# Turning the sampled tokens' key pages with ordinary matmuls by the identity

### Which function is being tuned?

```python
logits = jnp.einsum("bqkgd,bkqjsd->bkgqjs", qc, kg).astype(jnp.float32) * SCALE + bias      # selected
...
logits = jnp.einsum("bnqkgd,bntkd->bkgnqt", q, k).astype(jnp.float32) * SCALE + bias        # window
```

### Which lines change?

In `turn_keys` the transpose instruction is replaced by an ordinary matmul whose stationary operand is the page and whose moving operand is the 128x128 identity. Both compute page-transposed times identity into the same PSUM columns. There are 96 such instructions (24 units of four pages). Nothing else of the kernel is changed; all other transposes stay as they are.

```diff
@@ -1053,7 +1053,7 @@
                 if n >= 2:
                     pe.wait_ge(N.keys_ev, n - 1)
                 for x in range(4):
-                    last = tr(bank[2 + n % 2][:, P * x:P * x + P], kv[:, seq % KVS, P * x:P * x + P])
+                    last = mm(bank[2 + n % 2][:, P * x:P * x + P], kv[:, seq % KVS, P * x:P * x + P], ident, start=True, stop=True)
                     if x == 0 and n:
                         last.then_inc(kv_free[(seq - 1) % KVS], 1)
                 last.then_inc(N.keys_tr, 1)
```

### What did one profiled run look like?

One profiled execution on the slowest core, in us unless ns is written; L12 is line 12 of the kernel. 1 busy time (PEld: TensorE's weight loads), 2 busy tenths in 40 slices (PEclk: granted clock), 3 DMA queues, 4 the chain that ended last, 5 costly groups with the idle time before them and its releaser, 6 DMA issues.

```text
span 1183.2 us, 21097 instructions
## 1 busy us (share of the span) xinstructions
PE 1021.8 (86%) x8404; PEld 749.6 (63%) x8404; DVE 422.6 (36%) x901; ACT 248.6 (21%) x538; POOL 137.3 (12%) x180
## 2 busy tenths in 40 slices
PE   4867999965788867898999999974789799999998
PEld 2646633332244644576888888854578588878886
DVE  0344028888242537125994200047711300000000
ACT  2244021111043425212023320041110211100001
POOL 1100000011024210000111111011121011111110
PEclk9789999986897558798999999997889899999999
DMA  9883647999976491308644343454264334543440
GB/s 324 307 295 109 212 142 265 389 338 328 376 247 204 123 363 56 87 2 226 193 138 144 129 133 133 142 178 145 88 177 142 107 110 145 159 154 126 159 142 37
DMA packets 105580, 215.12 MB, mean 182 GB/s; under 512 B 20560, under 2 KB 53136, under 8 KB 105401
## 3 DMA queue, kind: packets, MB, share of 16 engines
q0 software_dynamic: 40160, 153.20, 38.2%
q1 hardware_dynamic: 63434, 57.81, 15.5%
q10 hardware_dynamic: 1904, 2.94, 0.7%
HBM read 210.63 MB, written 7.48 MB: 184 GB/s over the span
## 4 chain that ended last, share of the span: by engine, by line
PE 67%; DMA 10%; DVE 8%; SPq 7%; issue 6%; ACT 2%; DVEq 0%; POOL 0%; ACTq 0%; POOLq 0%
PE psum L1239 19%; PE psum L1230 18%; PE psum L1455 5%; DMA sb_arena<-in_cache_moba_kv 5%; PE psum L649 4%; SPq L378 3%; PE psum L797 3%; SPq L429 3%; PE psum L1214 3%; DVE sb_sq L2014 2%; DVE sb_sq L2018 2%; PE psum L833 2%; DMA sb_ring<-in_mlp_w 2%; PE psum L708 2%; DMA sb_ring<-in_attn_ada_w 1%
## 5 line engine op out<-in xcount | busy, mean ns | idle before, releaser
L1230 PE MATMUL psum<-sb_hT,sb_ring 128*128 128x264 f32 x1024 | 233.7, 392 | 13.4 <-ACT sb_hT L1504 6.8
L1239 PE MATMUL psum<-sb_arena,sb_ring 128*128 128x264 f32 x1024 | 229.1, 386 | 2.6 <-DVE sb_arena L2264 2.4
L1230 PEld LDWEIGHTS psum<-sb_hT,sb_ring 128*128 128x128 f32 x1024 | 197.2, 193 | 48.1 <-issue 6.8
L1239 PEld LDWEIGHTS psum<-sb_arena,sb_ring 128*128 128x128 f32 x1024 | 194.2, 190 | 36.3 <-issue 3.2
L649 PE MATMUL psum<-sb_cst,sb_arena 128*128 128x128 f32 (+3 forms) x451 | 85.4, 333 | 32.4 <-DVE sb_arena L2047 8.6
L649 PEld LDWEIGHTS psum<-sb_cst,sb_arena 128*128 128x128 f32 (+3 forms) x451 | 60.1, 167 | 51.5 <-issue 25.0
L2271 DVE SCALAR_TENSOR_TENSOR sb_xT<-psum,sb_mods,sb_xT 128x256 f32<-128x256 f32 (+1 forms) x16 | 7.7, 484 | 223.2 <-PE psum L1239 223.2
L833 PE MATMUL psum<-sb_ring,sb_hT 128*128 128x512 f32 (+1 forms) x192 | 79.4, 566 | 0.0
L2264 DVE TENSOR_TENSOR sb_arena<-sb_arena x16 | 19.7, 1256 | 127.7 <-ACT sb_arena L1742 108.8
L833 PEld LDWEIGHTS psum<-sb_ring,sb_hT 128*128 128x128 f32 x192 | 35.5, 190 | 44.2 <-issue 39.8
L585 POOL DMA_DIRECT2D sb_ring<-in_mlp_w x28 | 24.7, 883 | 317.5 <-issue 153.0
(11 more groups left out here) (432 smaller groups left out, 1092.2 us busy)
## 6 DMA issues: line engine op xcount, KB each, us to landing
sb_ring<-in_mlp_w POOLq DMA_DIRECT2D x64, 1024.0 KB, 5.9
sb_arena<-in_cache_moba_kv SPq DMA_DIRECT2D x108, 256.0 KB, 7.0
sb_ring<-in_attn_ada_w POOLq DMA_DIRECT2D x6, 2048.0 KB, 21.0
sb_ring<-in_mlp_ada_w POOLq DMA_DIRECT2D x6, 2048.0 KB, 12.2
sb_ring<-in_ssm_ada_w POOLq DMA_DIRECT2D x6, 2048.0 KB, 16.8
sb_ring<-in_mlp_ada_w POOLq DMA_DIRECT2D x12, 1024.0 KB, 6.6
sb_ring<-in_attn_w_in POOLq DMA_DIRECT2D x5, 2048.0 KB, 11.9
sb_arena<-in_cache_nsa_kv SPq DMA_DIRECT2D x64, 128.0 KB, 2.7
```

What stands on the lines that cost most here:

```text
L1230: last = mm(bank[m % 4][:, 0:T], panels[:, j, 256 * k + P * ch:256 * k + P * ch + P], hT[:, k, :], start=(k == 0), stop=(k == KC - 1))
L1239: last = mm(bank[2 * pair + c][:, 0:T], panels[:, j, 256 * f + P * c:256 * f + P * c + P], actT[:, 8 * j + f, :], start=(j == 0 and f == 0 ...
```

### How long did it take before?

| what | value |
|---|---|
| device time, three runs | 1173.54, 1175.76, 1183.33 us (median 1175.76) |
| span of the profiled execution | 1183.2 us |
| TensorE busy (matmul) | 1021.8 us, 86% |
| TensorE busy (weight load) | 749.6 us, 63% |
| VectorE busy | 422.6 us, 36% |
| ScalarE busy | 248.6 us, 21% |
| all transposes of sb_arena at line 649 | 451, busy 85.4 us, mean 333 ns |
| scoring matmuls, line 1069 | 768, busy 14.8 us, mean 204 ns |
| copies of turned keys, line 1689 | 24, first 367.4 us, last 416.8 us |

### What happened to the run time?

The kernel with ordinary matmuls takes 1185.68 us (median of 14 runs, 1179.25 to 1191.32), the kernel before 1177.47 us (median of 14, 1173.54 to 1183.71). Of all runs reported here, one of the kernel with every matmul doubled and one of the kernel before fell in a slower state of the chip and count in no ratio.

The account below looks back on a forecast made before the run. TensorE was taken to bound the key-page loop and, through it, the following loads' queue. A higher clock saves about 9 us (ceiling 10.4), queue pace takes back 2 to 3, leaving 6 us: 1169.5 us, range 1162 to 1179.

Parts of the forecast that it names:

- the price of a matmul: In the key-page loop, turning by matmul was put at 230 to 262 ns against 262 ns by transpose, saving at most 2 us.
- the path: The chain to the window loads was said to hold units 0 to 15, 64 transposes; the other 32 lie beside it.
- the 6 us that I forecast: Saving expected in the key-page loop from a higher clock, after the queue's own pace for key pages took 2 to 3 us.
- The slower outcome that I named: In the key-page loop, load and stream do not overlap: 421 ns a matmul, 10 us added, 1186 us; slower by over 1%: 0.07.
- The step about the clock: In the key-page loop, matmuls lift TensorE from 1.2 to 2.4 GHz, a unit taking 0.8 us, not 1.6; 40% for no rise.
- the twelve units that I counted on: Key-loop units left on the path if the clock rises by the fourth; they were to save about 9 us.

### Why was the prediction wrong?

I forecast 1169.5 us (range 1162 to 1179): a turned page was to cost about the same either way, and ordinary matmuls were to lift the clock in the key loop. Measured were 1185.68 us, 0.51% more than before.

**Main cause.** An ordinary float32 matmul shows as two passes in the trace, each a weight load and a stream, a transpose as one. The changed kernel has 96 more matmul records and 96 more weight loads for 96 replaced instructions. Turning four pages takes 1.09 us instead of 0.59 at 2.4 GHz and 2.01 instead of 1.05 at 1.2 GHz. In the stretch that ends with the last window-key load, single executions took 32.6 to 38.1 us with transposes (mean of six profiles 34.6) and 39.9 to 41.4 us with matmuls (mean of four 40.75). The difference, 6 us, is as large as the measured loss (0.51%, interval 0.29 to 0.73%). With each page turned by two transposes the kernel took 0.44% longer than before (0.15 to 0.73%); with a bfloat16 matmul on the upper halves of the numbers, one pass only, it took 0.12% less, no difference from the kernel before. What does not fit as well: with a quarter of the pages turned by float32 matmuls the kernel already took 0.58% longer (0.24 to 0.92%).

**The step that failed: the price of a matmul.** From the chain of waits of the kernel before I read eight matmuls of 8 columns at 189 ns each and four of 512 columns at 928 ns each, and so put a page turned by a matmul at 230 to 262 ns. Those eight pieces were four matmuls and those four were two. The listing says so: the line with four pieces is a loop over two halves, and 16 scoring matmuls appear as 32. Counted rightly the same row gives 1856 ns for 512 columns and 464 ns for 128; the measured page is 502 ns. With 64 pages on the path and 240 ns more for each, that is 15 us at the low clock, and 8 us (125 ns for each) at the high one; either outweighs the 6 us that I forecast. The slower outcome that I named had nearly the right price (421 ns), by the wrong reason: that load and stream do not overlap.

**The step about the clock.** I took it that transposes do not hold the clock up and that matmuls would, and that a unit of four pages (the prediction's "page") would then take 0.8 us instead of 1.6. The first profile of before showed the loop at 0.50, and I read one execution as a property of the kernel; a second showed it again. In two further executions of the unchanged kernel, with all pages turned by transposes, the clock was 1.00 from 385 to 395 us; with one-pass bfloat16 matmuls in their place it stayed at 0.50 through the loop in the one profile taken. The gain was mis-sized too: with the clock at 1.00 a unit turned by matmuls takes 1.46 us, 0.14 less than 1.60 us. For the twelve units that I counted on, that is under 2 us, not 9. The Trainium skill, "TensorE: Matmul & The Clock Gate", Part 4, says that transpose mode does not count as busy in the same way. The traces here do not bear that out as I used it: transposes with small scoring matmuls between them ran at 1.00 in a stretch in which TensorE was busy for 9.55 of 10 us. What does move the clock is partly shown: sixteen extra matmuls in two idle stretches of about 2 us at the head of the loop kept it at 1.00 from there. And over whole runs the mean granted clock goes with how many passes the turning takes, not with their kind: 0.897 with one bfloat16 matmul for each page, 0.900 to 0.903 with one transpose, 0.908 with two transposes and with one float32 matmul, 0.915 with two float32 matmuls. So the extra passes probably give some executions their clock back. That was not isolated.

**What was right.** TensorE paces the loop, and the window loads nearly set the end: apart from one profile, and from those in which the queue behind was relieved, the time after the last window load was 780.5 to 785.4 us. Turning only the selected keys by matmuls gave the whole loss (0.52%, interval 0.22 to 0.81%). That the window keys' units lie beside the path is not shown: turning only them by matmuls cost 0.35% (0.04 to 0.65%), and the times of these two kernels fit a cost spread evenly over all units as well.

**Where part of the price goes.** With the sixteen extra matmuls at the head, which held the clock at 1.00 there, both ways of turning took the same time as the kernel before (ratio 1.0003 each), with stretches of 31.2 us (transposes) and 33.1 us (matmuls). The matmuls gained 7 us of loop from the held clock, the transposes 3 us, since they stood idle for 3.8 us waiting for a page of keys and could not use their speed. The 2 us that are left between the two stretches are less than the intervals of the times can show. At the low clock a unit of four pages costs 0.96 us more by matmuls, at the high one 0.50 us; an execution whose clock is low at the head of the loop pays the more.

### What carries over to other kernels?

Count what a program statement becomes before dividing a row's time by its count: compare the loop in the listing with the "x" of the row. For float32 data a transpose instruction is the cheaper way to turn a tile, one pass against two, and a matmul by the identity is not a substitute for it. Take more than one profile before building on a granted clock: the same kernel showed 0.50 and 1.00 in the same stretch. And in a chain of waits a piece of a transfer runs from its issue to its landing: how long the engine stood idle for it is read from the engine's own waits.

### What did the runs show of the hardware?

A float32 matmul of 128 columns with 128 x 128 weights took 272 ns at 2.4 GHz and 502 ns at 1.2 GHz in a chain of such (251 ns for each of its two passes); a transpose of the same tile 147 and 262 ns; a bfloat16 matmul, reading every second 16-bit number, 135 ns at 1.2 GHz. The Trainium skill, "TensorE: Matmul & The Clock Gate", in its section "Terms", calls transpose mode four times faster for float32, without saying than what; against the ordinary float32 matmul the factor was 1.85 to 1.92 here, loads included. Towards the end of a wait of 3.8 us for a page of keys, which ended at 389.95 us, TensorE's clock fell: it was 1.00 up to 389 us, 0.63 on the mean over the next microsecond, and 0.50 from 390 to 395 us, in which the engine was fully busy again. And the same program on the same inputs showed either clock in the same loop.
